# Attention without mask products: the scan adds a bf16 identity from SBUF, parts stored by pair and span, stores from ScalarE

**Profiler page.** One profiled execution on the slowest core, in us unless ns is written; L12 is line 12 of the kernel. 1 busy time (PEld: TensorE's weight loads), 2 busy tenths in 40 slices (PEclk: granted clock), 3 DMA queues, 4 the chain that ended last, 5 costly groups with the idle time before them and its releaser, 6 DMA issues. The chain is left out here.

```text
span 3366.5 us, 49760 instructions
## 1 busy us (share of the span) xinstructions
PE 3155.3 (94%) x17836; PEld 2474.9 (74%) x17836; DVE 1661.5 (49%) x1967; ACT 1399.5 (42%) x2332; POOL 889.0 (26%) x936
## 2 busy tenths in 40 slices
PE   6999999799799799999999499999999999799998
PEld 6999999556588699999999355555555555466665
DVE  5111122387544411222222388998899897443442
ACT  5111111265311211112211278888888787344442
POOL 0000000254111000000000266776677675100000
PEclk8999999799899899999999699999999999899999
DMA  4122111455255421444431555343433410999995
GB/s 152 62 71 76 69 57 58 159 187 182 103 183 178 147 76 51 176 170 147 165 101 57 137 151 142 79 123 107 119 88 103 123 36 16 354 325 374 366 339 210
DMA packets 257393, 489.74 MB, mean 145 GB/s; under 512 B 27133, under 2 KB 142562, under 8 KB 245922
## 3 DMA queue, kind: packets, MB, share of 16 engines
q1 hardware_dynamic: 232450, 350.61, 32.3%
q0 software_dynamic: 24752, 136.63, 11.3%
HBM read 329.58 MB, written 157.59 MB: 145 GB/s over the span
## 5 line engine op out<-in xcount | busy, mean ns | idle before, releaser
L1736 POOL TENSOR_TENSOR att_w<-att_w,att_rest 128x1023 f32<-128x1023 f32 (+7 forms) x384 | 615.4, 1606 | 303.0 <-DVE att_rest L1703 289.9
L470 PE MATMUL projb_acc<-projb_x_hi,projb_w_hi 128*128 128x416 f32 x1280 | 451.0, 352 | 16.5 <-DVE projb_w_lo L452 16.5
L470 PE MATMUL projb_acc<-projb_x_hi,projb_w_lo 128*128 128x416 f32 x1280 | 449.2, 351 | 0.0
L470 PE MATMUL projb_acc<-projb_x_lo,projb_w_hi 128*128 128x416 f32 x1280 | 448.9, 351 | 0.0
L1564 PEld LDWEIGHTS att_wT_acc<-const_ident,att_w 128*128 128x128 f32 x2176 | 236.9, 142 | 210.2 <-issue 152.9
L1653 ACT ACTIVATE att_rest<-att_z,att_bias 128x1024 f32<-128x1024 f32 (+7 forms) x384 | 333.3, 868 | 85.4 <-PE att_z L1610 55.5
L1703 DVE TENSOR_TENSOR_SCAN att_rest<-att_rest,att_zero 128x128 f32<-128x128 f32 (+7 forms) x256 | 355.0, 1402 | 23.2 <-ACT att_rest L1653 23.1
L292 PE MATMUL proja_acc<-proja_x_hi,proja_w_hi 128*128 128x416 f32 x1000 | 353.7, 354 | 0.8 <-DVE proja_x_lo L265 0.7
L292 PE MATMUL proja_acc<-proja_x_hi,proja_w_lo 128*128 128x416 f32 x1000 | 351.8, 352 | 0.0
L292 PE MATMUL proja_acc<-proja_x_lo,proja_w_hi 128*128 128x416 f32 x1000 | 350.0, 350 | 0.0
L1564 PE MATMUL att_wT_acc<-const_ident,att_w 128*128 128x128 f32 x2176 | 314.9, 281 | 31.2 <-ACT att_k_tok L1668 14.8
(11 more groups left out here) (256 smaller groups left out, 4910.4 us busy)
## 6 DMA issues: line engine op xcount, KB each, us to landing
smp_k_pages<-in_cache_k SPq DMA_DIRECT2D x128, 512.0 KB, 7.2
smp_v_pages<-in_cache_v SPq DMA_DIRECT2D x128, 512.0 KB, 7.2
proj_b<-projb_out POOLq DMA_DIRECT2D x32, 1040.0 KB, 4.4
proj_a<-proja_out POOLq DMA_DIRECT2D x24, 1040.0 KB, 4.5
kq_hi<-early_area POOLq DMA_DIRECT2D x16, 1024.0 KB, 6.0
kq_lo<-early_area POOLq DMA_DIRECT2D x16, 1024.0 KB, 8.9
att_q_hi<-kq_hi SPq DMA_DIRECT2D x60, 256.0 KB, 4.1
att_q_lo<-kq_lo SPq DMA_DIRECT2D x60, 256.0 KB, 5.1
```

Of the source, the lines that this page charges most:

```text
L470: mm = pe.matmul(acc[:, q, 0:size], w[:, b, k, :], x[:, k, at:at + size], start=(k == 0 and w is w_hi and x is x_hi), stop=(k == KD - 1 an ...
L1736: pool.tensor_tensor(these, these, passed[:, 1:size], ALU.mult).then_inc(w_made, 1)
```

**Timings so far.**

| what | value |
|---|---|
| time, median of 3 runs | 3365.73 us (3361.44 to 3368.91) |
| profiled execution: its own time, its span | 3368.11 us, 3366.5 us |
| busy: TensorE, VectorE, ScalarE, GpSimd | 3155.3, 1661.5, 1399.5, 889.0 us |
| prompt attention, about 1885 to 2863 us: uncarried scans (L1703) | 256, 355.0 us in all |
| carried scans (L1703) | 128, 299.3 us in all |
| GpSimd products (L1736) | 384, 615.4 us in all |
| mask products (L1601) | 256, median 219 ns |
| TensorE's wait before the first logits of the prompt attention | 18.49 us, ended by a load of the keys |
| TensorE busy in 860 to 1800 us (output product and second projection) | 897.67 of 940 us |

**Reference program.**

```python
def sb_block(q_blk, q_start, k, v, bias):
    valid = k_pos[None, :] < q_pos[:, None]
    z = jnp.einsum('bqhd,bkhd->bhqk', q_blk, k) + bias[None, :, None, None]
    lneg = jnp.where(valid, jax.nn.log_sigmoid(-z), 0.0)
    suffix = lax.cumsum(lneg, axis=3, reverse=True) - lneg
    w = jnp.where(valid, jnp.exp(jax.nn.log_sigmoid(z) + suffix), 0.0)
    return jnp.einsum('bhqk,bkhd->bqhd', w, v)
```

**Patch.** The mask products and the mask go. For a tile with the diagonal the scan begins at 0 and adds a row of `begin`, an identity in the tile's last 128 columns that lies in SBUF as bf16: at the diagonal the running product becomes 1, and what is beyond the diagonal stays 0. GpSimd multiplies all columns of such a tile. The high and low parts are stored in the layout in which a pair and a span are loaded, so that fewer, larger loads bring them in. The stores of both projections are issued from ScalarE in place of GpSimd. Two ScalarE tables are loaded ahead, the early load of weights in `gla` moves behind one of its waits, the first pair's turns are spread over every second beat, and a product with the values waits for its own turn only.

```diff
-                if not carried:
-                    pe.matmul(z_ps[:, n % 2, size - P:size], c.ident_bf[:, :], c.diag_mask[:, :], start=True,
-                              stop=False, skip_group_check=True)
...
-                              k2[:, pair % 2, h, lo + at:lo + end].bitcast(F32R),
-                              start=carried or end < size, stop=False, skip_group_check=True)
+                              k2[:, pair % 2, (lo + at) // BANK, h, 0:end - at].bitcast(F32R),
+                              start=True, stop=False, skip_group_check=True)
...
+        begin = s.sb("begin", [P, 1024], BF16)
...
-            dve.memset(rest[:, :, 1024:], 1.0).then_inc(setup, 1)
+            dve.memset(begin[:, :], 0.0).then_inc(setup, 1)
+            dve.memset(rest[:, :, 1024:], 0.0).then_inc(setup, 1)
+            dve.wait_ge(setup, 3)
+            dve.tensor_copy(begin[:, 1024 - P:1024], c.ident_bf[:, :]).then_inc(setup, 1)
...
+                    passing = rest[:, n % n_rest, 1024 - size:1024][:, ::-1]
                     if carried:
                         dve.wait_ge(carry_saved, save_no[pair, t, h])
-                    passing = rest[:, n % n_rest, 1024 - size:1024][:, ::-1]
-                    dve.tensor_tensor_scan(passing, passing, zero[:, 0:1].broadcast_to([P, size]),
-                                           carry_of(t, h) if carried else rest[:, n % n_rest, 1024:1025],
-                                           ALU.mult, ALU.add).then_inc(scanned, 1)
+                        dve.tensor_tensor_scan(passing, passing, zero[:, 0:1].broadcast_to([P, size]),
+                                               carry_of(t, h), ALU.mult, ALU.add).then_inc(scanned, 1)
+                    else:
+                        dve.tensor_tensor_scan(passing, passing, begin[:, 1024 - size:1024][:, ::-1],
+                                               rest[:, n % n_rest, 1024:1025], ALU.mult, ALU.add).then_inc(scanned, 1)
...
-                    passed = rest[:, n % n_rest, 1024 - size:1024]
+                    passed = rest[:, n % n_rest, 1024 - size:1025]
+                    n_passed = size - 1 if carried else size
...
-                    these = weight(pair, phase, h, t, 0, size - 1)
-                    pool.tensor_tensor(these, these, passed[:, 1:size], ALU.mult).then_inc(w_made, 1)
+                    these = weight(pair, phase, h, t, 0, n_passed)
+                    pool.tensor_tensor(these, these, passed[:, 1:n_passed + 1], ALU.mult).then_inc(w_made, 1)
...
+                sp.dma_start(k2[:, pair % 2, :, :, :], k_parts[pair].rearrange("u e p h n -> (e p) u (h n)")
+                             ).then_inc(in_k[pair % 2], 16)
...
-                    pool.dma_start(parts[0][ds(no * P, P), :], high(0, SEQ).bitcast(F32)).then_inc(parts_stored, 16)
-                    pool.dma_start(parts[1][ds(no * P, P), :], low(0, SEQ).bitcast(F32)).then_inc(parts_stored, 16)
...
+                act.dma_start(dst[ds(jb * P + row, P), :], out[:, b, :]).then_inc(stored[b], 16)
+                if kind == "parts":
...
+                    for part, made in enumerate((high, low)):
+                        for h in range(2):
+                            act.dma_start(to[part, h, :, ds(jb * NCH, NCH), :],
+                                          made(0, SEQ).bitcast(F32)[h * HD:(h + 1) * HD, :].rearrange("p (u n) -> p u n", n=BANK)
+                                          ).then_inc(parts_stored, 16)
```

More of the change, by code:

```diff
@@ L110, in build_constants @@
     c.ident_bf = c.scope.sb("ident_bf", [P, P], BF16)
-    c.diag_mask = c.scope.sb("diag_mask", [P, P], BF16)
     with nc.Block() as block:
@@ L115, in _ @@
         def _(pool):
-            for t in (c.ident, c.ident_bf, c.diag_mask):
+            for t in (c.ident, c.ident_bf):
                 pool.memset(t[:, :], 0.0).then_inc(zeroed, 1)
-            pool.wait_ge(zeroed, 3)
+            pool.wait_ge(zeroed, 2)
             for t in (c.ident, c.ident_bf):
@@ L121, in _ @@
                                    pattern=[[-1, P]], channel_multiplier=1).then_inc(c.consts_ready, 1)
-            pool.affine_select(out=c.diag_mask[:, :], in_=c.diag_mask[:, :], compare_op=ALU.is_gt, fill=MASKED,
-                               base=0, pattern=[[-1, P]], channel_multiplier=1).then_inc(c.consts_ready, 1)
 def normalise_project(nc, c, name, x_tile, job, tail):
@@ L207, in parts @@
                                    ACT.Copy).then_inc(x_hi_made, 1)
+            act.preload_act_table_set("sqrt_and_others")
             act.wait_ge(eps_set, 1)
@@ L231, in evict @@
                                    ACT.Sigmoid if gate else ACT.Copy).then_inc(copied, 1)
+                if gate:
+                    act.wait_ge(gate_made, (n - first_gate) * n_spans + n_spans)
+                else:
+                    act.wait_ge(copied, n * n_spans + n_spans)
+                act.wait_ge(gain_in, 32)
+                act.dma_start(dst[ds(n * P, width), :], out[0:width, b, :]).then_inc(stored[b], 16)
             evict(0, 0, 0, P, False, False)
             over_blocks(act, evict)
+            act.wait_ge(stored[0], 16 * (blocks // 2 + 1))
+            act.wait_ge(stored[1], 16 * (blocks // 2))
         @block.vector
@@ L324, in _ @@
             over_blocks(pe, step)
[L326 to L338, removed]
 def project(nc, c, name, xnT, jobs, parts, early):
@@ L420, in step @@
                         if q == 0 and from_tile(no, 1):
-                            act.wait_ge(parts_stored, no * 32)
+                            act.wait_ge(parts_stored, no * 64)
                         act.activation(high(at, size), acc[:, q, 0:size], ACT.Copy).then_inc(high_made, 1)
+                if kind == "gate":
+                    act.wait_ge(gate_made, no * n_spans + n_spans)
+                else:
+                    act.wait_ge(copied, n * n_spans + n_spans)
+                act.wait_ge(gain_in, 16 * len(jobs))
+                _, _, _, dst, row = jobs[j]
+                act.dma_start(dst[ds(jb * P + row, P), :], out[:, b, :]).then_inc(stored[b], 16)
+                if kind == "parts":
+                    act.wait_ge(high_made, no * n_spans + n_spans)
+                    act.wait_ge(low_made, no * n_spans + n_spans)
+                    to = parts[j].rearrange("a u e p h n -> e h p (a u) n")
+                    for part, made in enumerate((high, low)):
[3 more added lines that the diff above has]
+                                          ).then_inc(parts_stored, 16)
             over_blocks(act, step)
+            act.wait_ge(stored[0], 16 * (n_blocks // 2))
+            act.wait_ge(stored[1], 16 * (n_blocks // 2))
+            act.wait_ge(parts_stored, 64 * n_parts)
         @block.vector
@@ L658, in _ @@
             span(0, 3)
-            early.load(sp)
             sp.wait_ge(logit_cp, 5)
             gate_weights(1)
+            early.load(sp)
             def run(h, is_last):
@@ L1356, in attention_schedule @@
         for m in range(4):
-            put(7 + m if pair == 0 else 40 * (pair - 1) + LAG + 1 + 2 * m, ("turn", pair, m))
+            put(6 + 2 * m if pair == 0 else 40 * (pair - 1) + LAG + 1 + 2 * m, ("turn", pair, m))
     order = []
@@ L1383, in prompt_attention @@
     k_rows, v_rows, g_rows = 0, D, 3 * D
-    k_parts, q_parts = 0, D
+    k_parts, q_parts = parts
     order = attention_schedule()
@@ L1422, in prompt_attention @@
         s = Scope(nc, stack, "att")
-        k2 = s.sb("k2", [P, 2, 2, SEQ])
+        k2 = s.sb("k2", [P, 2, NCH, 2, BANK])
         q_hi, q_lo = (s.sb(n, [P, NCH, 2, BANK]) for n in ("q_hi", "q_lo"))
@@ L1438, in prompt_attention @@
             s.sems("in_g", 2)
-        in_first_k, in_first_q = ({(u, lo): s.sem(f"{name}{u}_{lo}") for u, lo in pieces} for name, pieces in (
-            ("in_first_k", ((0, 0), (0, 1), (1, 0), (2, 0), (2, 1), (3, 0))), ("in_first_q", ((0, 0), (0, 1), (2, 0), (2, 1)))))
+        in_first_k = s.sems("in_first_k", NCH)
         k_stored, v_stored, out_stored = s.sems("k_stored", 2), s.sem("v_stored"), s.sems("out_stored", 2)
@@ L1456, in _, with load_first_k @@
         def _(sp):
[L1457 to L1464, removed]
-            def load_k(pair):
[L1467 to L1475, removed]
+            def load_k(pair):
+                sp.dma_start(k2[:, pair % 2, :, :, :], k_parts[pair].rearrange("u e p h n -> (e p) u (h n)")
+                             ).then_inc(in_k[pair % 2], 16)
+            def load_first_k(u):
+                sp.dma_start(k2[:, 0, u, :, :], k_parts[0, u].rearrange("e p h n -> (e p) (h n)")).then_inc(in_first_k[u], 16)
             def load_q(pair, g):
                 for part, dst in enumerate((q_hi, q_lo)):
[L1479 to L1482, removed]
+                    sp.dma_start(dst[:, g, :, :], q_parts[pair, g, part].rearrange("p h n -> p (h n)").unsqueeze(0)
+                                 .broadcast_to([2, HD, 2 * BANK])).then_inc(in_q[g], 16)
             def load_raw(pair, m):
@@ L1492, in load_gate @@
```

(33 more changed lines are left out.)

**Predicted.** The prediction took TensorE and VectorE both to run near their limit in the prompt attention (193.5 and 181.6 of 200 us). It summed 3366 + 140 for scans - 15 for attention's start to 3490 us, range 3400 to 3570.

**After the run.** New time over old: 1.0431, so slower.

The changed kernel took 3509.43 us (median of 4 runs, 3508.78 to 3511.69), against 3364.62 us of the kernel before (4 runs): a ratio of 1.0431, 95% interval 1.0413 to 1.0449. The change costs about 145 us.

The account below looks back on a forecast made before the run.

Parts of the forecast that it names:

- the rest of the diff: Stores from ScalarE and remaining edits, beside a TensorE 95% busy in the projections: forecast to change nothing.
- the first mechanism: Prompt attention: uncarried scans with both inputs in SBUF must take turns with GpSimd's products; 140 us more.
- Its price: Uncarried attention scans: 16 long per pair 0.8 us more each, 100 us in 8 pairs; 16 short 0.3 more, 40 us.
- the 4.0 forecast: Attention beat between scans if VectorE and GpSimd take turns: 2.07 + 0.15 + 1.77 = 4.0 us, 1.0 more.
- The start of attention: Larger pieces by pair may shorten the 18.5 us wait there and the slow beats behind it: 15 us back.
- the mask products' 256 x 219 ns: Attention: mask products removed, 56 us of TensorE; VectorE's 91% leaves only part of that to be had.
- The rival named there: Attention: bf16-operand scans do not exclude GpSimd; beats keep their length or lose the mask product; 3320 us; chance of faster 0.12.

**Why the prediction came out right, and what in it was wrong.**

The prediction was 3490 us, slower; 3509 us were measured. Two costs make up the loss: 98.8 us because VectorE's scans and GpSimd take turns, and 81.8 us because the loads of the queries became slow; the rest of the diff wins 38.5 us back. The prediction had the first mechanism right and the second not at all, and two errors in its sum nearly cancelled.

**The scan and GpSimd take turns: right, and the main cause.** The prediction said that a scan whose second operand moved from PSUM to SBUF would have to wait for GpSimd's product. It does: the 256 scans without a carry (those of the tiles with the diagonal) took 497.4 us where they took 355.0. With the identity put back into PSUM, as the same bf16 row, they took 355.2 us and the kernel 3410.60 us, 98.8 less. With nothing but an f32 zero moved to SBUF in the kernel before, they took 494.2 us and that kernel 3458.44 us, 91.6 more than unchanged (3366.84, 7 runs). The Trainium skill, page "SBUF — State Buffer", section "Who interferes with whom", states that a VectorE instruction with two SBUF inputs contends with a GpSimd instruction that reads SBUF, and that one with at most one such input, outside the 2-port modes, does not. The traces agree: a 2.07 us scan became 3.29 us behind a product of 1.77 us, and the carried scans, which take their zeros from PSUM, stayed at 298.7 us (299.3 before). What the prediction did not price is that GpSimd is held in turn: its 384 products grew from 615.4 to 663.0 us, and its 128 copies of one column, which save the carry, from 23.8 to 120.1; with the identity in PSUM they were back at 616.0 and 24.0.

**Its price: the term was too large.** The prediction put 140 us on it, and the scans did grow by 142.4 us; from one scan of 896 columns to the next it took 3.79 us where it had taken 2.96, not the 4.0 forecast. But the stage pays only about 92 to 99 us, the change of the kernel's time in those two runs. The step that failed was to take the longer scans one for one as time of the stage. Part of the longer scans went into gaps that were there anyhow: from the end of the first pair of heads to the end of the seventh VectorE was idle for 64.9 of 700 us before and for 56.4 of 691 with the identity in PSUM, but for 35.0 of 764.5 in the changed kernel. Scaled from six pairs to eight that is, as an estimate, 28 to 40 us of the 44 to 48 by which the scans grew more than the kernel's time.

**The start of attention: wrong in sign.** The prediction expected 15 us back from larger pieces. The stretch from the end of the projection to the end of the first pair grew by 81.2 us, from 197.5 to 278.7. The load of the queries has a leading repeated dimension of 2 and moved at 46 to 57 GB/s, with 0.13 of the DMA engines' time in use, and keys and token rows came late behind it. With each such load as two transfers of 64 partitions the kernel took 3427.65 us, 81.8 less, and the same bytes moved mostly at 217 to 401 GB/s. The prediction looked at the size of the pieces and not at the shape of the transfer. The Trainium skill, page "DMA: Bandwidth & Descriptors", section "Rules for kernel authors", states that an outermost dimension of c under 16, such as a repeated leading one, holds the transfer to at most c engines. The trace agrees: two of sixteen is 0.125, and it shows 0.13. With this edit and the identity in PSUM together the stretch was 184.5 us, 13.0 less than before, near the 15 forecast; whether the larger pieces earn it, or other lines of the diff, was not tried.

**The rest of the diff: not nothing.** With both costs taken away, the identity in PSUM and the query loads by half, the kernel took 3328.32 us, 0.9886 times the kernel before (0.9869 to 0.9902). Of these 38.5 us 13.2 lie in pairs 2 to 8: each of pairs 2 to 7 takes 114.7 us, not 116.7. That the mask products' 256 x 219 ns would be had only in part fits this: VectorE is busy 185.5 of 200 us there; but no run took the mask products away alone. About 11 lie ahead of attention, which the prediction put at zero. In the changed kernel TensorE's wait for the small gate weights in the linear attention fell from 13.1 to 6.4 us and its wait for normalised rows at the start from 20.0 to 17.3 us; which lines of the diff earn this was not tried.

**The sum as measured:** 98.8 for the scans, 81.8 for the queries, 38.5 back: 142 us, against the 145 between the two medians. That 125 was forecast is in part luck: 140 for the scans was some 41 too much, and the start and the rest together cost 43 where 15 were to come back.

**The rival named there** (the scan with bf16 does not hold up GpSimd, 3320 us) is refuted by the traces; its time is near that of the kernel with both costs away, 3328 us.

**What to carry to other kernels.**

Where VectorE and GpSimd work side by side, look at where both inputs of each VectorE instruction lie: a constant moved from PSUM to SBUF cost 92 us here though no instruction did more work. The hold goes both ways: GpSimd's copies of one column grew from 23.8 to 120.1 us. A load with a leading, repeated dimension of 2 moved here at 46 to 57 GB/s: look for flat stretches at a low rate with transfers in line, and split a repeated load by copies. When the total agrees with the forecast, check the terms by stage all the same.

**What the runs showed of the hardware that was not expected.**

- A scan that waits for GpSimd ends a little sooner than its full time behind the product: 1.88 us after it where alone it takes 2.07 us, and in the linear attention of the kernel before 1.08 where alone it takes 1.22. Whether a part of the scan passes during the wait, or the product lets go before its recorded end, the traces do not show. The wait stands in the trace as a longer instruction, not as idle time.
- The waiting goes both ways: a GpSimd copy of one column takes 0.19 us alone and up to 2.18 us while a scan with both inputs in SBUF runs.
- A scan takes the same time with an f32 zero from PSUM, with a bf16 row from PSUM or, with no product under way, with an operand in SBUF: 256 scans in 355.0 and 355.2 us; 1.81 us for 768 columns in all three.
- TensorE's clock fell in the slow start. From 1960 to 2000 us of the changed kernel, behind 20 us in which it had been busy for 4.57, it was busy for 3.30 of 40 us at a granted clock of 0.50, that is 1.2 GHz. Four transposes of 128 columns that took 0.60 us earlier in this pair took 1.09 us there. With the query loads by half TensorE was busy for 32.60 us of the same 40, at a granted clock of 1.00. The busy time of that stretch, in the changed kernel and with the query loads by half, and the two groups of transposes in the timeline:

```profile
1960.00:2000.00 40.00, 3.30 (x15) 2.93 (x16) 0.69 (x1) 0.60 (x1) 1.23 (x1) 0.50 0.42 126
...
1960.00:2000.00 40.00, 32.60 (x178) 18.56 (x176) 40.00 (x25) 27.55 (x36) 33.60 (x20) 1.00 0.15 40
```

```profile
1932.54 0.60 PE L1588 MATMUL att_wT_acc<-const_ident,att_raw_k 128*128 128x128 f32 x4
...
1998.67 1.09 PE L1588 MATMUL att_wT_acc<-const_ident,att_raw_k 128*128 128x128 f32 x4 [22.99 <-ACT att_k_tok L1629]
```
